# A hybrid encoder block on eight cores: every product in plain float32, marks for four tokens at once, seven DMA slots

## Chip, cores and metric

One Trainium2 chip, all 8 NeuronCores, each with 128 of the 1024 tokens. The metric is the device time of one execution in microseconds, of the slowest core. The engines are TensorE (PE; PEld are its weight loads), VectorE (DVE), ScalarE (ACT), GpSimd (POOL) and SyncE (SP), which issues the DMAs.

## The reference, cut to what matters

One layer: RMSNorm, one wide projection, a convolution branch, an attention branch with low-rank query and keys/values, a merge, and a feed-forward part that picks 16 of 16384 single-neuron experts for each head and token. All data are float32.

```python
n = rms_norm(x, norm_mix_g)
z = n @ w_in            # glu_a, glu_b, q_c, c_kv, k_rope, gate_c, gate_m
y_conv = silu(layer_norm(causal_depthwise_conv31(glu_a * sigmoid(glu_b)))) @ w_pw
y_mla = latent_attention(q_c, c_kv, k_rope)          # 8 heads, block-causal mask
h = x + (sigmoid(gate_c + b0) * y_conv + sigmoid(gate_m + b1) * y_mla) @ w_out
xn = rms_norm(h, norm_ffn_g)
q = xn @ peer_w_q       # 8 heads, two halves of 128
# top 16 keys of 128 for each half, top 16 of the 256 sums, softmax g over them
act = gelu(u_tab[idx] @ xn) * g
h = h + sum_k act[k] * v_tab[idx[k]]
return rms_norm(h, norm_final_g)
```

## The kernel before

Each core makes the keys and values of all 1024 tokens and everything else for its own 128. The experts aren't gathered. The whole table `u_tab` (64 MB) is multiplied with the core's tokens, 32 panels of 512 experts (`hidden`), and a matrix `gmat` [expert, token] holds the softmax weight where a token chose the expert and zero elsewhere; the gelu of the products, turned (`hidden_turned`), times `gmat` gives `weighed`, which is multiplied with the whole table `v_tab`, 32 panels of 4 tiles of 128 experts (`values`). `gmat` is made of marks: for each token one matrix with a one in the row of the first key number and the weight (in two float16 parts) there (`hot1`), one with a one at the second key number (`hot2`), and their product on TensorE (`g`, a job for 4 tokens).

Large weights come as slots of 1 MB (128 x 2048 float32) through a ring of `RING` = 5 slots; a slot is loaded again when `used` says that TensorE is through with it. The slots go in one order, written by hand: 8 for the gated unit (`S_GLU`), 8 for the gates, 4 each for `convout`, `mlaout` and `out`, 8 for the router, 64 of `u_tab` (`S_U`), 64 of `v_tab` (`S_V`).

From the key/value products on, a large product is made of three in a rounded format (fp32r), which the function `split_piece` issues for half a slot (a piece, 128 x 1024): ScalarE copies the piece rounded to `hi_part` (`round_piece`, L911); VectorE or GpSimd takes the remainder, piece minus rounded copy, and writes it over the piece (`take_rest`, L419; `lo_engine` says which engine); TensorE adds hi x hi (L534), hi x lo (L535) and rest x hi (L539). `three` does the same for operands that are made on the chip (L566 to L568): the tokens `xall` (remainder L1174), scores, attend. Their remainders are L1312, L1314, L1290, L1564 and so on. In plain float32 are made the gated unit (L598), the query path, `vup`, the key scores, and the first half of panels 0 to 4 of the up table (`HALF_SPLIT`, `whole_chunks`, L547).

The order of the work on each engine is the order of its function; engines meet at semaphores. `jobs()` lists TensorE's jobs with the PSUM banks that they take and the engine that reads them out; a job waits (`wait_banks`) until the job before it in its banks is read. On VectorE the marks, four tokens x three instructions (`one_hot`, L1546 and L1548, 128x128 each), stand between the remainders of the panels; the selection is turned (`selT`) after panel `SEL_PANEL` = 11, and the jobs `g` follow in panels 12 to 31. On VectorE also stand the depthwise convolution (`convolve`, 31 taps, L1263), the rotation of the queries (L1330 to L1334), the search of the best keys (L1472 and on), `key_numbers` (`pick`, L1519 to L1524), and `weigh` (L1558).

## Time and profile before

| | us |
|---|---|
| median of 3 runs (lowest, highest) | 873.44 (870.95, 874.16) |
| span of the profiled execution, slowest core (core 7) | 865.4 |
| spans of the 8 cores | 848.4 to 865.4 |
| TensorE busy, core 7 | 708.3 (82%) |
| VectorE busy | 755.1 (87%) |
| ScalarE busy | 484.8 (56%) |
| GpSimd busy | 436.6 (50%) |
| moved by DMA | 191 MB, mean 221 GB/s |

The profiled execution is known by its span, from the first to the last instruction of a core; its device time isn't listed apart. Busy is the time in which an engine ran an instruction; a busy TensorE is not at its peak, as matmuls are pipelined and their recorded spans overlap: how fast they follow is read from their starts, best from those of their weight loads (PEld), of which each record has one. A plain float32 matmul shows as two records, a rounded one as one. PEclk is the mean granted clock of TensorE as a share of 2.4 GHz. "Idle before" is what ended an engine's idle time.

### The profile page before, as it was taken

How to read it: one execution, taken by the hardware profiler on the slowest of the kernel's cores; microseconds unless marked ns; L12 is line 12 of the kernel's file. 1: busy time of each engine (PE TensorE's matmuls, PEld its weight loads, DVE VectorE, ACT ScalarE, POOL GpSimd, SP SyncE). 2: the span in 40 equal slices, each digit the busy share in tenths (PEclk: the TensorE clock that was granted, in tenths of full speed). 3: DMA queues.
4: the chain of work that ended last, by engine and by line, in shares of the span. 5: the costliest groups of instructions: out<-in, count | busy, mean ns of one | idle time of the engine just before them, and what ended most of it. 6: DMA issues, size and time to landing. Idle time of an engine off the chain costs nothing.

```text
span 865.3 us, 9470 instructions; the slowest of 8 cores (848.4 to 865.4 us)
## 1 busy us (share of the span) xinstructions
PE 724.5 (84%) x3316; PEld 590.2 (68%) x3316; DVE 752.3 (87%) x1190; ACT 484.4 (56%) x603; POOL 433.6 (50%) x176
## 2 busy tenths in 40 slices
PE   5996694999997899677877777677699999999995
PEld 5996674788885676455756565556588888677774
DVE  2879699554668899999699999999996999999996
ACT  2436554543945864545555556555565666666663
POOL 2364986510365796865555555455443334333331
PEclk9887686789998999887677778867788889999999
DMA  8988571200259888775745465455579999999891
GB/s 264 336 285 234 177 235 57 97 1 1 99 183 302 281 284 290 262 242 195 242 155 190 173 205 200 161 184 198 189 219 317 341 308 306 314 312 302 316 311 64
DMA packets 28639, 191.05 MB, mean 221 GB/s; under 512 B 3336, under 2 KB 3592, under 8 KB 6960
## 3 DMA queue, kind: packets, MB, share of 16 engines
q1 hardware_dynamic: 28592, 190.45, 66.2%
q8 instruction: 26, 0.43, 0.2%
q14 instruction: 21, 0.17, 0.1%
HBM read 189.92 MB, written 0.52 MB: 220 GB/s over the span
## 4 chain that ended last, share of the span: by engine, by line
DVE 68%; PE 14%; ACT 5%; issue 4%; DMA 4%; POOL 4%; SPq 1%; DVEq 0%; ACTq 0%
DVE rest_part L419 25%; DVE hot L1548 13%; DVE hot L1546 7%; DVE conv L1263 6%; DMA wkv<-wkv 2%; PE ps L539 2%; POOL xall_lo L1174 2%; PE ps L534 2%; PE ps L535 2%; DVE a_lo L1564 2%; DVE weighed L1558 2%; PE ps L566 2%; PE ps L568 2%; PE ps L567 2%; ACT hi_part L911 2%
## 5 line engine op out<-in xcount | busy, mean ns | idle before, releaser
L419 POOL TENSOR_TENSOR rest_part<-ring,hi_part 128x1024 fp32r<-128x1024 f32 x144 | 372.7, 2608 | 354.0 <-ACT hi_part L911 353.9
L911 ACT ACTIVATE hi_part<-ring 128x1024 fp32r<-128x1024 f32 x302 | 298.8, 1051 | 44.1 <-PE ps L539 23.4
L419 DVE TENSOR_TENSOR rest_part<-ring,hi_part 128x1024 fp32r<-128x1024 f32 x158 | 294.6, 1890 | 16.2 <-ACT hi_part L911 15.7
L1548 DVE TENSOR_SCALAR hot<-iota,selT 128x128 f16<-128x128 f16 x256 | 126.2, 532 | 0.0
L534 PE MATMUL ps<-hi_part,x_hi 128*128 128x512 f32 x268 | 125.7, 469 | 0.1
L535 PE MATMUL ps<-hi_part,x_lo 128*128 128x512 f32 x268 | 120.7, 450 | 0.0
L539 PE MATMUL ps<-rest_part,x_hi 128*128 128x512 f32 x268 | 98.2, 452 | 21.4 <-DVE rest_part L419 19.6
L534 PE MATMUL ps<-hi_part,a_hi 128*128 128x512 f32 x256 | 107.2, 419 | 0.0
L535 PE MATMUL ps<-hi_part,a_lo 128*128 128x512 f32 x256 | 104.2, 407 | 0.0
L539 PE MATMUL ps<-rest_part,a_hi 128*128 128x512 f32 x256 | 85.2, 416 | 12.0 <-DVE rest_part L419 12.0
L539 PEld LDWEIGHTS ps<-rest_part,x_hi 128*128 128x128 f32 x268 | 59.3, 226 | 40.5 <-DVE rest_part L419 24.1
L1263 DVE SCALAR_TENSOR_TENSOR conv<-u,vec,conv 128x128 f32<-128x128 f32 x240 | 84.3, 423 | 0.0
L1546 DVE TENSOR_SCALAR hot<-iota,selT 128x128 f16<-128x128 f16 x128 | 69.0, 539 | 3.2 <-ACT selT L1132 3.2
L534 PEld LDWEIGHTS ps<-hi_part,x_hi 128*128 128x128 f32 x268 | 61.5, 229 | 14.0 <-issue 1.0
L837 PE MATMUL ps<-hot,hot 128*128 128x128 f16 x256 | 26.1, 264 | 53.1 <-DVE hot L1548 53.1
L535 PEld LDWEIGHTS ps<-hi_part,x_lo 128*128 128x128 f32 x268 | 60.9, 227 | 13.6 <-issue 1.2
L539 PEld LDWEIGHTS ps<-rest_part,a_hi 128*128 128x128 f32 x256 | 49.3, 199 | 30.0 <-DVE rest_part L419 20.6
L1136 ACT ACTIVATE gmat<-ps 128x512 f32<-128x512 f32 x32 | 34.2, 1072 | 52.2 <-PE ps L837 52.2
L837 PEld LDWEIGHTS ps<-hot,hot 128*128 128x128 f16 x256 | 19.7, 118 | 62.5 <-issue 45.5
L1121 ACT ACTIVATE hid<-ps,stat 128x512 f32<-128x512 f32 x32 | 22.0, 688 | 66.4 <-PE ps L539 66.4
L535 PEld LDWEIGHTS ps<-hi_part,a_lo 128*128 128x128 f32 x256 | 51.2, 200 | 9.7
L534 PEld LDWEIGHTS ps<-hi_part,a_hi 128*128 128x128 f32 x256 | 51.2, 200 | 9.7
(250 smaller groups left out, 1116.3 us busy)
## 6 DMA issues: line engine op xcount, KB each, us to landing
ring<-utab SPq DMA_DIRECT2D x64, 1024.0 KB, 5.7
ring<-vtab SPq DMA_DIRECT2D x64, 1024.0 KB, 6.9
ring<-wfront SPq DMA_DIRECT2D x35, 1024.0 KB, 9.1
xall<-xall SPq DMA_DIRECT2D x8, 512.0 KB, 20.2
xtok<-xtok SPq DMA_DIRECT2D x8, 512.0 KB, 8.3
wkv<-wkv SPq DMA_DIRECT2D x1, 1280.0 KB, 21.5
ring<-wfront SPq DMA_DIRECT2D x2, 512.0 KB, 8.6
wq<-wq SPq DMA_DIRECT2D x1, 1024.0 KB, 17.5
```

Of the source, the lines that this page charges most:

```text
L419: eng.tensor_tensor(rest_part[place], ring[place], hi_place(q), ALU.subtract).then_inc(S["lo_" + lo_engine(q)], 1)
L534: mm(to, x_h, hi[:, k, :], start=first, stop=False)
L535: mm(to, x_l, hi[:, k, :], start=False, stop=False)
L539: last = mm(to, x_h, lo[:, k, :], start=False, stop=last_one)
L566: mm(to, a_hi, b_hi, start=first, stop=False)
L837: last = mm(ps[:, 5 + i % 3, t * P:(t + 1) * P], hot2[:, i % 2, t, :], hot1[:, i % 2, part, t, :], start=part == 0, stop=part == 1)
L911: fn(hi_place(q), ring[:, s % RING, q % 2], ACT.Copy).then_inc(S["hi_ready"], 1)
L1121: read_out(fn(hid[:, p, :], ps[:, p % 2, :], ACT.Gelu_apprx_tanh, scale=col(C_HSS)), "hidden", p)
L1136: read_out(fn(gmat[:, :, G_TOK * i:G_TOK * (i + 1)].rearrange("p a t -> p t a"), ps[:, 5 + i % 3, :].rearrange("p (t a) -> p t a", a=P), A ...
L1263: ins = dv.scalar_tensor_tensor(conv[:, c, :], u[:, c, k:k + P], vec[:, w:w + 1], conv[:, c, :], ALU.mult, ALU.add)
L1546: dv.tensor_scalar(hot2[:, i % 2, t, :], iota16[:], selT[:, 1, tok:tok + 1], None, ALU.is_equal)
L1548: ins = dv.tensor_scalar(hot1[:, i % 2, part, t, :], iota16[:], selT[:, 0, tok:tok + 1], selT[:, 2 + part, tok:tok + 1], ALU.is_equal, ALU ...
```

## The change

- `split_piece`, `three`, `take_rest`, `round_piece` and all that they need go: no rounded copy and no remainder anywhere. `whole_chunks` multiplies a slot as it is, 4 products of 128x128 by 128x512; `scores`, `attend` and the key/value products take one product where `three` made three. The 128-column products and the gated unit stay.
- ScalarE then reads out of PSUM what VectorE read with a remainder before (`absorb`, `ckvT`, `probsT`, `vup`, `mT`), one copy each. The remainders of GpSimd go; it keeps the gating and the rotation of the keys.
- `RING` is 7; the first 5 slots are loaded in the same order as before.
- The marks of a job are made by four instructions of 128x512 on broadcast operands (`one_hots`), behind one another on VectorE with nothing between; `SEL_PANEL` is 14, so two jobs `g` follow each of panels 15 to 30.
- The loads of `wqn`, the biases, the rotation tables, `wkT`, `wv` and `gain_out` no longer wait for a job and stand earlier in SyncE's order.

The diff, cut to its core:

```diff
-RING = 5
+RING = 7
-SEL_PANEL = 11
+SEL_PANEL = 14
...
-        def split_piece(q, products):
-            hi = hi_place(q).rearrange("p (k n) -> p k n", k=2)
-            lo = rest_part[:, q // 2 % RING, q % 2].rearrange("p (k n) -> p k n", k=2)
-            wait_hi(pe, q)
-            for k in range(2):
-                x_h, x_l, to, first, last_one = products(k)
-                mm(to, x_h, hi[:, k, :], start=first, stop=False)
-                mm(to, x_l, hi[:, k, :], start=False, stop=False)
-            wait_lo(pe, q)
-            for k in range(2):
-                x_h, x_l, to, first, last_one = products(k)
-                last = mm(to, x_h, lo[:, k, :], start=False, stop=last_one)
-            last.then_inc(S["used"], 1)
...
         for p in range(PANELS):
             wait_banks(pe, "hidden", p)
-            if p < HALF_SPLIT:
-                whole_chunks(S_U + 2 * p, xnT, 0, p % 2)
-            else:
-                split_chunks(S_U + 2 * p, x_hi, x_lo, 0, p % 2)
-            split_chunks(S_U + 2 * p + 1, x_hi, x_lo, 4, p % 2)
+            for half in range(2):
+                whole_chunks(S_U + 2 * p + half, xnT, 4 * half, p % 2)
...
         for i in range(PANELS):
-            pe.wait_ge(S["a_ready"], i + 1)
+            wait_read(pe, "hiddenT", i)
             for n in range(4):
                 a = 4 * i + n
-                split_piece(2 * S_V + a, lambda k: (a_hi[:, i % 2, n, :], a_lo[:, i % 3, n, :], ps[:, 6 + k, :], a == 0,
-                                                    a == TILES - 1))
+                rows = slot_ready(S_V + a // 2)[:, a % 2 * D:(a % 2 + 1) * D]
+                for k in range(2):
+                    last = mm(ps[:, 6 + k, :], weighed[:, i % 3, n, :], rows[:, k * HALF:(k + 1) * HALF], start=a == 0,
+                              stop=a == TILES - 1)
+                last.then_inc(S["used"], 1)
...
-        def one_hot(i):
+        def one_hots(i):
             if i >= 2:
                 wait_job(v, "g", i - 2)
-            for t in range(G_TOK):
-                tok = G_TOK * i + t
-                dv.tensor_scalar(hot2[:, i % 2, t, :], iota16[:], selT[:, 1, tok:tok + 1], None, ALU.is_equal)
-                for part in range(2):
-                    ins = dv.tensor_scalar(hot1[:, i % 2, part, t, :], iota16[:], selT[:, 0, tok:tok + 1],
-                                           selT[:, 2 + part, tok:tok + 1], ALU.is_equal, ALU.mult)
+            group = [P, G_TOK, P]
+            numbers = iota16[:].unsqueeze(1).to_broadcast(group)
+            chosen = [selT[:, k, G_TOK * i:G_TOK * (i + 1)].unsqueeze(2).to_broadcast(group) for k in range(4)]
+            dv.tensor_tensor(same1[:, i % 2], numbers, chosen[0], ALU.is_equal).then_inc(S["same_ready"], 1)
+            dv.tensor_tensor(hot2[:, i % 2], numbers, chosen[1], ALU.is_equal)
+            v.wait_ge(S["same_ready"], i + 1)
+            for part in range(2):
+                ins = dv.tensor_tensor(hot1[:, i % 2, part], same1[:, i % 2], chosen[2 + part], ALU.mult)
             ins.then_inc(S["hot_ready"], 1)
```

What TensorE does in one panel of the down table, before (the turning of the hidden values, then pieces; `hi_part_125` and so on are the places of the rounded copies):

```order
L574 MATMUL ps<-tabs,hid 128x128 x4
L534 MATMUL ps<-hi_part_125,a_hi 128x512
L535 MATMUL ps<-hi_part_125,a_lo 128x512
L534 MATMUL ps<-hi_part_125,a_hi 128x512
L535 MATMUL ps<-hi_part_125,a_lo 128x512
L539 MATMUL ps<-rest_part,a_hi 128x512 x2
```

and now, a whole panel and the next turning:

```order
L445 MATMUL ps<-tabs,hid 128x128 x4
L713 MATMUL ps<-ring,weighed 128x512 x8
L445 MATMUL ps<-tabs,hid 128x128 x4
L713 MATMUL ps<-ring,weighed 128x512 x8
```

Six products of a piece have become two, straight from the ring, and between the four pieces of a panel TensorE has no wait for another engine's copy.

On VectorE one job's marks and the remainder behind them, before (`hot_146` is `hot2`, `hot_145` `hot1`):

```order
L1546 TENSOR_SCALAR hot_146<-iota_147,selT 128x128
L1548 TENSOR_SCALAR hot_145<-iota_147,selT 128x128 x2
L1546 TENSOR_SCALAR hot_146<-iota_147,selT 128x128
L1548 TENSOR_SCALAR hot_145<-iota_147,selT 128x128 x2
L419 TENSOR_TENSOR rest_part<-ring,hi_part_129 128x1024
```

and now, two jobs (`hot_114` is `hot2`, `hot_113` `hot1`):

```order
L1228 TENSOR_TENSOR same_115<-iota_116,selT 128x512
L1229 TENSOR_TENSOR hot_114<-iota_116,selT 128x512
L1232 TENSOR_TENSOR hot_113<-same_115,selT 128x512 x2
L1228 TENSOR_TENSOR same_115<-iota_116,selT 128x512
L1229 TENSOR_TENSOR hot_114<-iota_116,selT 128x512
L1232 TENSOR_TENSOR hot_113<-same_115,selT 128x512 x2
```

Twelve instructions of a job are four, each of four times the elements, and no remainder stands between jobs.

## Rows read from the trace of the kernel before

**Rows 1.** Busy time by stage, core 7: stretch, length, engines, PEclk, DMA share, GB/s
```profile
core 7 of [0, 1, 2, 3, 4, 5, 6, 7], span 865.4 us
...
9.60:316.60 307.00, 266.65 (x1393) 232.87 (x1394) 229.86 (x390) 164.27 (x246) 167.20 (x66) 0.85 0.60 188
316.60:641.90 325.30, 242.77 (x1039) 185.80 (x1038) 314.71 (x635) 176.48 (x193) 188.47 (x76) 0.80 0.60 205
641.90:857.40 215.50, 198.72 (x889) 153.06 (x887) 206.46 (x156) 139.18 (x156) 80.74 (x32) 1.00 0.87 299
```

**Rows 2.** TensorE's waits: waiting line, awaited line, total us, times, longest
```profile
PE ps L837 <- DVE hot L1548: 59.8, 22, 5.5
PE ps L539 <- DVE rest_part L419: 20.0, 5, 9.4
...
PE ps L574 <- DVE qrot L1334: 11.7, 1, 11.7
PE ps L566 <- POOL xall_lo L1174: 6.1, 2, 5.5
```

**Rows 3.** Timeline of VectorE, core 7, one panel of stage V: start, us, instruction
```profile
699.15 3.43 DVE L419 TENSOR_TENSOR rest_part<-ring,hi_part 128x1024 fp32r<-128x1024 f32 x1
702.51 0.68 DVE L1558 TENSOR_TENSOR weighed<-ps,gmat 128x512 f32<-128x512 f32 x1
...
705.98 3.43 DVE L419 TENSOR_TENSOR rest_part<-ring,hi_part 128x1024 fp32r<-128x1024 f32 x1
```

**Rows 4.** Tiles pick and hot: duration ns min/median/max, first and last start
```profile
L1522 DVE TENSOR_TENSOR pick<-pick,best_keyf x2: 4453/4470/4487, 373.7 to 390.3; 128x2048 f32<-128x2048 f32 x2
...
L1548 DVE TENSOR_SCALAR hot<-iota,selT x256: 296/303/2505, 425.3 to 634.6; 128x128 f16<-128x128 f16 x128
```

**Rows 5.** Timeline of weight loads at PEclk 1.00, plain (L547) and rounded
```profile
325.42 0.19 PEld L547 LDWEIGHTS ps<-ring,xnT 128*128 128x128 f32 x1 [0.24 <-issue]
325.85 0.19 PEld L547 LDWEIGHTS ps<-ring,xnT 128*128 128x128 f32 x1 [0.24 <-issue]
...
327.80 0.19 PEld L534 LDWEIGHTS ps<-hi_part,x_hi 128*128 128x128 f32 x1
328.03 0.19 PEld L535 LDWEIGHTS ps<-hi_part,x_lo 128*128 128x128 f32 x1
```

**Rows 6.** Timeline of weight loads at PEclk 0.81, rounded products
```profile
434.05 0.21 PEld L534 LDWEIGHTS ps<-hi_part,x_hi 128*128 128x128 f32 x1
434.31 0.22 PEld L535 LDWEIGHTS ps<-hi_part,x_lo 128*128 128x128 f32 x1
```

**Rows 7.** Timeline of VectorE: convolution steps alone and beside GpSimd
```profile
24.22 7.43 DVE L1263 SCALAR_TENSOR_TENSOR conv<-u,vec,conv 128x128 f32<-128x128 f32 x28
...
113.79 20.52 DVE L1263 SCALAR_TENSOR_TENSOR conv<-u,vec,conv 128x128 f32<-128x128 f32 x42
```

**Rows 8.** Timeline of TensorE: products of one job of marks, one turning
```profile
565.25 0.62 PE L837 MATMUL ps<-hot,hot 128*128 128x128 f16 x8
...
704.60 0.60 PE L574 MATMUL ps<-tabs,hid 128*128 128x128 f32 x4
```

**Rows 9.** Busy time by stretch, core 0
```profile
640.00:700.00 60.00, 60.00 (x248) 50.08 (x247) 46.69 (x46) 39.91 (x45) 22.28 (x9) 0.81 0.96 318
```

**Rows 10.** Busy time by stretch, core 7
```profile
300.00:350.00 50.00, 48.36 (x200) 33.31 (x200) 49.17 (x148) 29.10 (x36) 38.63 (x16) 1.00 0.97 288
...
640.00:700.00 60.00, 57.45 (x257) 43.99 (x257) 53.44 (x45) 41.50 (x48) 26.28 (x10) 1.00 0.99 324
745.00:840.00 95.00, 86.59 (x391) 67.05 (x391) 95.00 (x71) 61.61 (x70) 34.91 (x14) 1.00 0.89 309
...
363.00:368.00 5.00, 0.00 (x0) 0.00 (x0) 4.83 (x11) 0.00 (x0) 1.03 (x1) 0.50 0.03 11
...
376.00:384.00 8.00, 5.89 (x23) 4.53 (x22) 7.93 (x4) 3.79 (x5) 5.79 (x2) 0.81 0.78 265
525.00:533.00 8.00, 4.98 (x19) 3.75 (x18) 8.00 (x10) 4.14 (x5) 7.03 (x3) 0.81 0.72 266
```

More of the change, by code:

```diff
@@ L401, in read_out @@
         ins.then_inc(read_at[name][0], 1)
-    def wait_hi(eng, q):
-        eng.wait_ge(S["hi_ready"], SPLIT_INDEX[q] + 1)
-    def wait_lo(eng, q):
-        which = lo_engine(q)
-        eng.wait_ge(S["lo_" + which], sum(lo_engine(k) == which for k in SPLIT_PIECES if k <= q))
-    def hi_place(q):
-        return hi_part[HI_PLACE[q]][:]
-    def take_rest(eng, q):
-        wait_hi(eng, q)
-        place = (slice(None), q // 2 % RING, q % 2)
-        eng.tensor_tensor(rest_part[place], ring[place], hi_place(q), ALU.subtract).then_inc(S["lo_" + lo_engine(q)], 1)
     def flat(ap):
@@ L452, in _ @@
         load(tabs[:], d["tabs"], S["tabs_in"])
-        for s in range(1, RING):
+        for s in range(1, 5):
             slot(s)
@@ L476, in _ @@
         token_rows(3, KT)
-        slot(KC)
-        slot(KC + 1)
-        wait_job(sp, "qlat")
+        load(wqn[:], d["wqn"], S["wqn_in"])
         load(gate_bias[:], d["gate_bias"], S["bias_in"])
@@ L546, in whole_chunks, with whole_panel @@
                 c = first_chunk + k
-                last = mm(ps[:, bank, :], lhs[:, c, :], w[:, k, :], start=c == 0, stop=c == KC - 1)
+                last = mm(ps[:, bank, :], lhs[:, c, :], w[:, k, :], start=not started and c == 0, stop=c == KC - 1)
             used(last)
-        def two_chunks(q, hi, lo, c, bank, started=False):
-            split_piece(q, lambda k: (hi[:, c + k, :], lo[:, c + k, :], ps[:, bank, :], not started and c + k == 0,
-                                      c + k == KC - 1))
-        def split_chunks(s, hi, lo, first_chunk, bank, started=False):
-            for n in range(2):
-                two_chunks(2 * s + n, hi, lo, first_chunk + 2 * n, bank, started)
-        def split_panel(s, hi, lo, bank, started=False):
-            for half in range(2):
-                split_chunks(s + half, hi, lo, 4 * half, bank, started)
-        def three(to, a_hi, a_lo, b_hi, b_lo, first, last_one):
-            mm(to, a_hi, b_hi, start=first, stop=False)
-            mm(to, a_lo, b_hi, start=False, stop=False)
-            return mm(to, a_hi, b_lo, start=False, stop=last_one)
+        def whole_panel(s, lhs, bank, started=False):
+            for half in range(2):
+                whole_chunks(s + half, lhs, 4 * half, bank, started)
         def turned(bank, tiles):
@@ L690, in scores @@
                 for m in range(LC):
-                    three(to, qlatT_hi[:, m, h, :], qlatT_lo[:, m, h, :], ckvT_hi[:, m, cols], ckvT_lo[:, m, cols], m == 0, False)
-                last = three(to, qext_hi[:, h, :], qext_lo[:, h, :], kext_hi[:, cols], kext_lo[:, cols], False, True)
+                    mm(to, qlatT[:, m, h, :], ckvT[:, m, cols], start=m == 0, stop=False)
+                last = mm(to, qext[:, h, :], kext[:, cols], start=False, stop=True)
             done(last)
@@ L698, in _ @@
                 wait_read(pe, "ckvT", m, g)
-        pe.wait_ge(S["ext_lo_ready"], 2)
+        for g in range(2):
+            wait_read(pe, "qrot", g)
+            wait_read(pe, "krot", g)
+        pe.wait_ge(S["mask_in"], 32)
         scores(0)
@@ L728, in _ @@
                     for t in range(KT):
[L729 to L730 removed]
+                        last = mm(ps[:, 6 + m, 0:2 * P], kvs[:, t, feats], probsT[:, t, :], start=t == 0, stop=t == KT - 1)
                     done(last)
@@ new lines, in _ @@
+        gated(0, KC)
+        wait_read(pool, "kv", KT - 1)
+        pool.wait_ge(S["rope_in"], 32)
+        one, two = halves(kvs[:, :, LORA:KV])
+        cos, sin = rope_all[:, 0], rope_all[:, 1]
+        t1, t2 = key_turn[:, 0], key_turn[:, 1]
+        tt(t1, one, cos, ALU.mult)
+        tt(t2, two, sin, ALU.mult).then_inc(S["krot_step"], 1)
+        pool.wait_ge(S["krot_step"], 1)
+        tt(halves(krot)[0], t1, t2, ALU.subtract).then_inc(S["krot_step"], 1)
+        pool.wait_ge(S["krot_step"], 2)
@@ L1212, in _ @@
+        tt(t1, one, sin, ALU.mult)
+        tt(t2, two, cos, ALU.mult).then_inc(S["krot_step"], 1)
+        pool.wait_ge(S["krot_step"], 3)
+        tt(halves(krot)[1], t1, t2, ALU.add).then_inc(S["krot_ready"], 1)
     @block.vector
@@ L1454, in _ @@
         inverse(col(C_HSS), col(C_HSS), D, "hvar_ready")
-        for n in range(2, 4):
-            rests(2 * S_ROUTER + 4 * n)
         def best_of_heads(h):
```

413 lines of the change are left out of this document (79 added, 334 removed).

## The prediction

> **What bounds the kernel now.** I read the spans, then busy time by stage, then what TensorE waits for, then one panel's worth of VectorE. The slowest core is core 7 with 865.4 us [rows 1]; the two dies stand alike. That is 8.0 us under the median of 873.44 us; I make the sum against the span and add 8.0 for what lies around it.
>
> Three stages [rows 1]. Projections, attention and router run from the first product at 9.6 us to 316.6 (TensorE busy 266.7 of 307.0 us). The up table, stage U, 32 panels, ends at 641.9 (TensorE 242.8 of 325.3, VectorE 314.7). The down table, stage V, 32 panels, ends at 857.4 (VectorE 206.5 of 215.5). In stage U TensorE waits 59.8 us for the marks of L1548 and 20.0 for remainders of L419 [rows 2]. In stage V a panel of VectorE is 6.83 us, from one slow remainder at 699.15 to the next at 705.98: four remainders, of which this one takes 3.43 us, a weighing of 0.68 and the remainder of the weighed values [rows 3]. A mark took 0.30 us at the median and 2.5 at worst, with GpSimd at work on its own remainders [rows 4]. So from 316.6 us on VectorE, slowed by GpSimd, sets the time and TensorE follows. The change takes the remainders off both.
>
> **What a product costs.** A plain float32 product is two records on TensorE; their weight loads start 0.43 us apart at granted clock 1.00, 0.86 us for 512 columns. The three rounded ones start 0.23 apart, 0.69 us together [rows 5]. So plain costs TensorE 0.17 us more. At granted clock 0.81 the rounded ones are 0.26 apart, 0.79 together [rows 6]; the plain one has no row of 512 columns there. Bounds: 0.86 if it doesn't slow, 0.86/0.8125 = 1.06 if it scales; I take 1.06, as its 0.43 is two passes of 512 at 2.4 GHz with nothing to spare, where the rounded 0.23 has some. So 0.81 costs a plain product 23% and the rounded ones 15%.
>
> **Front (to 316.6 us): 0.** TensorE pays: gates 32 products at 0.81, 32 x 0.27 = 8.6; key and value 64 of 320 columns at 0.81, 0.16 more each, 10.4; scores 48 x 0.17 at full clock or 0.27 = 9.6; attend 64 of 256 columns, 0.07 each, 4.4; conv, mlaout and out 48 x 0.17 = 8.2; router 5.4. Sum 46.6. It is paid back by waits: of the 40.4 us idle, 11.7 before L1334 and 6.1 before L1174 [rows 2], and nearly all of the 22.6 in smaller waits (for L944's copies, merged, qlatT_lo), have their cause in remainders or in VectorE beside GpSimd: a convolution step took 0.265 us alone (28 in 7.43) and 0.49 beside GpSimd (42 in 20.5) [rows 7], 84 of the slow ones lie before the rotation, 19 us. Gone: about 37. The matmuls that ran at clock 0.50 after those waits give some 9 more, and 3 us of other waits stay. So U starts where it did. Bounds: 37 us later if each wait moves to another (below), 15 earlier if the key/value products hide. The load order changes too: wqn and the small tables go ahead of two ring loads, gain_out before the panels instead of behind the marks; all these land tens of us before use, and the start is in order as before. Nothing.
>
> **Stage U: -85.** 32 x 8 x 0.86 = 219.9; the first panels' queries and key scores 2.3; eight mark products span 0.62 us and overlap the next by 0.16 [rows 8], 32 jobs x 0.5 = 16; selT and two turns 1.4. Sum 240 for 325.3.
>
> Hidden beneath: the marks, now four instructions of 512 elements for twelve of 128. The trace has none such. Nearest: 0.68 us for 128x512 [rows 3]; 128x2048 with a broadcast beside GpSimd 4.47 [rows 4], 1.12 per 512. I take 0.68, GpSimd being idle: 2.7 us a job, 5.4 a panel, under TensorE's 6.9. If the cover fails see D. The retrieval ahead of them reached its last multiplication at 390.3 us, remainders between [rows 4]; now it has VectorE to itself and ends at about 402, held by the exponential behind panel 11 (316.6 + 12 x 6.9 + 2); selT is due behind panel 14, 422. No wait. ScalarE loses its rounding and keeps 0.7 us a panel, 2.1 more for two marks' copies.
>
> **Stage V: +18.** 219.9 plus 30 turns of 0.44 (0.60 less the overlap) [rows 8] = 233.4 for 215.5. VectorE keeps a weighing of 0.68 in 7.3 us.
>
> **Transfers: 0.** A panel is 2.1 MB in 6.87 us, 305 GB/s. Core 7 drew 324 from 640 to 700 us, core 0 318 [rows 9, 10], all eight at once, and there are seven slots for five. Bound: 309 GB/s, the mean of core 7 later, is enough as well; at 290 it would be 0.4 us a panel, 24 us in all.
>
> **Tail: 0.** 8.0 us from the last product to the span's end, on other engines.
>
> 865.4 - 85.3 + 18 = 798, with 8.0: **806 at full clock**.
>
> **The clock.** Core 7 was at 1.00 from 300 to 350 us with TensorE 97% busy, nearly half the products of the panels there plain, and from 745 to 840 [rows 10]. But it was at 0.81 by 376 and still at 533, just after TensorE had stood still at the lower level, 1.2 GHz (363 to 368) [rows 10]; cores 0 to 5 were also at 0.81 from 640 to 700 us [rows 9], cores 6 and 7 not. One such stretch is 160 us; at 0.81 a product-bound 160 us does what 130 did: 30 us. The changed kernel has hardly any standstill of TensorE after 60 us, so fewer stretches than the two of cores 0 to 5; but no core was spared one, and the slowest of eight counts. I take one: **832 + 4 = 836 us is the forecast**.
>
> The Trainium skill ("TensorE: Matmul & The Clock Gate", "Part 1: The HAM clock gate") says that three cores of a die in dense matmuls bring the die to 13/16, and it stays there while the load lasts. Rows 10 speak against it at 300 to 350 and 745 to 840 us, rows 9 for it at 640 to 700. By that rule the time would be C's below.
>
> **The rivals.**
> A. No stretch: 806. For: 745 to 840 us, dense and at 1.00 on all cores. Against: each core had one.
> B. Two, as cores 0 to 5: 866.
> C, the other side: stages U and V at 0.81 throughout. Their 473 us of TensorE work grow by 0.222: +105, **911, slower by 4%**. It decides from 67/105, 64% of the two stages at 0.81; in the kernel before it was half on six cores. For: dense work on all cores at once is what the change makes of these stages. Against: rows 10.
> D. The marks bound: at 1.12 us an instruction two jobs take 9.0, and they start only when the pair before is used up, so 2.1 us late in 16 panels: 34, which is 840 at full clock and up to 870.
> E. Waits in the front move instead of going: up to 37 us, 843 at full clock. Speaks against it that the engines that were late lose a third of their work there.
> F. The change doesn't make TensorE the bound: then L419's place would be held by something of 1.17 us in 6.87 on VectorE; there is only the 0.68. Excluded.
>
> **The numbers.** Forecast 0.32, A 0.25, B 0.18, C 0.15, D and E 0.10. The range, 800 to 900, leaves out the best of A and most of C. About 0.5% of the time, 4 us, is what a measurement tells from none. Faster: forecast, A, half of B, most of D and E, 0.66; same, from B, 0.07; slower: C, and stretches longer than B's, 0.27.
>
> **What would show it.** Right: TensorE over 95% busy from 100 us on, weight loads 0.43 apart at 1.00; U near 240 us and V near 233 where the clock is 1.00; hardly a wait before the mark products (L699 of the new code); GpSimd under 5%, VectorE under 40%; U's start within 6 us of 316. Wrong: panels of 8.4 us through both tables (C); waits for hot1 (D); waits for ring loads; the forecast itself if the slowest core shows none or two stretches.

## The result and the profile after

The changed kernel took 767.92 and 767.65 us in the two executions in which no core left the full clock, for 870 to 874 of the kernel before; the ratio is 0.882 with a 95% interval of 0.8771 to 0.8869. The prediction of 836 us, with a range of 800 to 900, was too high by 68. The two other executions took 794.16 and 796.84 us (the median of all four is 781.04), each because one pair of neighbouring cores (6 and 7, then 0 and 1) took 792 to 795 at a mean clock of 0.96 while the others took 764 to 766; the ratio leaves these out, and the experiments come back to them.

The page of the profiled execution, slowest core 0: busy time by engine, granted clock by fortieths of the span, the chain that ended last, and the costliest groups of products and marks (busy us, mean ns, idle before and what ended it).

```profile
span 766.1 us, 6587 instructions; the slowest of 8 cores (764.6 to 766.1 us)
...
PE 747.7 (98%) x2536; PEld 402.2 (53%) x2536; DVE 271.9 (35%) x717; ACT 153.8 (20%) x251; POOL 20.4 (3%) x22
...
PEclk9999999999999999999999999999999999999999
...
PE 97%; DMA 1%; ACT 0%; SPq 0%; DVE 0%; issue 0%; DVEq 0%; ACTq 0%
...
L434 PE MATMUL ps<-ring,xnT 128*128 128x512 f32 x576 | 251.9, 594 | 0.4 <-ACT xnT L861 0.4
L713 PE MATMUL ps<-ring,weighed 128*128 128x512 f32 x512 | 224.9, 592 | 0.0
...
L1228 DVE TENSOR_TENSOR same<-iota,selT 128x512 f16<-128x512 f16 x32 | 22.0, 687 | 59.8 <-PE ps L699 42.4
L1232 DVE TENSOR_TENSOR hot<-same,selT 128x512 f16<-128x512 f16 x64 | 41.1, 683 | 0.0
```

The same three stages as in [rows 1], now core 0, up to the start of U, of V and to the last product; the columns are as there.

```profile
9.00:286.80 277.80, 276.14 (x1105) 178.93 (x1106) 117.83 (x365) 90.45 (x170) 20.24 (x18) 1.00 0.65 218
286.80:524.70 237.90, 237.90 (x801) 114.17 (x800) 129.26 (x312) 57.78 (x72) 0.00 (x0) 1.00 0.84 279
524.70:758.10 233.40, 233.40 (x634) 108.99 (x632) 20.73 (x30) 0.69 (x1) 0.00 (x0) 1.00 0.80 265
```

And all that TensorE waited for on that core, which answers to [rows 2]:

```profile
PE ps L469 <- DMA ring<-wfront: 9.6, 2, 8.9
PE ps L445 <- DVE h_own L1126: 0.4, 1, 0.4
PE ps L434 <- ACT xnT L861: 0.4, 1, 0.4
```

TensorE works without a gap from its first data to its last product; VectorE has fallen from setting the pace to 35%. Between the profiled executions the span goes from 865.4 to 766.1 us, and the stages make up all of it: the front 307.0 to 277.2 from the first product at 9.6 us, so that U starts 29.8 us earlier (286.8 for 316.6), U 325.3 to 237.9 (-87.4), V 215.5 to 233.4 (+17.9), and 8.0 us behind the last product as before. So there are two things to explain: why the front gained 30 us where no gain was forecast, and why the clock stayed at 1.00. A stretch, below, is a spell at the granted clock 0.81, which lasts some 160 us.

### The profile page after: what moved, and what is told of

The parts are those of the page before. It is cut to its first block, busy times and chain, and to the rows that moved or that the text cites. A ratio compares the mean times of both kernels' runs of the same rounds, so it can differ in the third digit from the quotient of the medians.

```text
span 766.1 us, 6587 instructions; the slowest of 8 cores (764.6 to 766.1 us)
## 1 busy us (share of the span) xinstructions
PE 747.7 (98%) x2536; PEld 402.2 (53%) x2536; DVE 271.9 (35%) x717; ACT 153.8 (20%) x251; POOL 20.4 (3%) x22
## 4 chain that ended last, share of the span: by engine, by line
PE 97%; DMA 1%; ACT 0%; SPq 0%; DVE 0%; issue 0%; DVEq 0%; ACTq 0%
PE ps L434 41%; PE ps L713 29%; PE ps L469 5%; PE ps L487 4%; PE ps L596 4%; PE ps L556 4%; PE ps L445 3%; PE ps L699 2%; PE ps L557 2%; DMA ring<-wfront 1%; PE ps L580 1%; PE ps L494 1%; PE ps L655 0%; PE ps L529 0%; PE ps L606 0%; PE ps L509 0%
## 5 line engine op out<-in xcount | busy, mean ns | idle before, releaser
L434 PE MATMUL ps<-ring,xnT 128*128 128x512 f32 x576 | 251.9, 594 | 0.4 <-ACT xnT L861 0.4
L713 PE MATMUL ps<-ring,weighed 128*128 128x512 f32 x512 | 224.9, 592 | 0.0
L434 PEld LDWEIGHTS ps<-ring,xnT 128*128 128x128 f32 x576 | 107.7, 190 | 127.3 <-issue 127.3
L713 PEld LDWEIGHTS ps<-ring,weighed 128*128 128x128 f32 x512 | 94.9, 190 | 108.1 <-issue 108.1
L469 PE MATMUL ps<-xgain,ring 128*128 128x158 f32 x256 | 38.9, 317 | 9.6 <-DMA ring<-wfront 9.6
L469 PEld LDWEIGHTS ps<-xgain,ring 128*128 128x128 f32 x256 | 38.2, 206 | 10.0 <-DMA ring<-wfront 8.9
L1232 DVE TENSOR_TENSOR hot<-same,selT 128x512 f16<-128x512 f16 x64 | 41.1, 683 | 0.0
L487 PE MATMUL ps<-wkv,xall 128*128 128x320 f32 x128 | 34.6, 432 | 0.0
L556 PE MATMUL ps<-ckvT,qlatT 128*128 128x512 f32 x64 | 30.1, 592 | 0.0
L434 PE MATMUL ps<-ring,nown 128*128 128x512 f32 x64 | 28.5, 599 | 0.0
```

What stands on the lines that cost most here:

```text
L434: last = mm(ps[:, bank, :], lhs[:, c, :], w[:, k, :], start=not started and c == 0, stop=c == KC - 1)
L469: last = mm(ps[:, t, part * OWN:(part + 1) * OWN], w[:, c, part * P:(part + 1) * P], xgain[:, c, :], start=c == 0, stop=c == KC - 1)
L487: last = mm(ps[:, 1 + t % 5, 0:KV], xall[:, t, c, :], wkv[:, c, :], start=c == 0, stop=c == KC - 1)
L556: mm(to, qlatT[:, m, h, :], ckvT[:, m, cols], start=m == 0, stop=False)
L713: last = mm(ps[:, 6 + k, :], weighed[:, i % 3, n, :], rows[:, k * HALF:(k + 1) * HALF], start=a == 0, stop=a == TILES - 1)
L1232: ins = dv.tensor_tensor(hot1[:, i % 2, part], same1[:, i % 2], chosen[2 + part], ALU.mult)
```

## The experiments

Twelve kernels ran, on two chips: marks12, pauses, front_rounded, before_again, ring5, gp_load, pauses_short and round_v on one; front_kv, after_again, wake and gp_front on the other. The kernel before took 869 to 873 us in the median beside each. Since the clock makes its own differences, kernels are compared below by cores that show the same clock, and a median is given beside them.

**The kernel before, again (before_again).** No edit.

> The kernel before once more, for its clock. If the 0.81 stretches belong to the kernel, they come at the same places as in the profile shown (from about 24 us in the gated unit on six cores, 373 to 535 on all, 560 to 720 on six), within 20 us. If they are chance or belong to the chip that it ran on, they come elsewhere or not at all, with the time at 870 all the same where VectorE paces it.

It took 871.12 us, the slowest core's span 868.4, so 2.7 us lie around the span. The clock's stretches moved: core 7, at 0.81 in the gated unit in the profile of before, was at 1.00 there, and other cores changed places too. So where a stretch falls isn't fixed by the program, and the total stays at 870 whichever core has how many: with VectorE setting the pace the kernel before was nearly blind to TensorE's clock.

**Only router and tables plain (front_rounded).** Projections, attention and output keep their rounded copies and remainders; the marks stay twelve instructions and the slots five. VectorE's remainders between the marks are gone with the rest:

```
 def is_split(q):
-    first_panels = 2 * S_U <= q < 2 * S_U + 4 * HALF_SPLIT
-    return q >= 2 * S_GATE and not (first_panels and (q // 2 - S_U) % 2 == 0)
+    return 2 * S_GATE <= q < 2 * S_ROUTER
...
```

> The kernel before with only the router and both tables in plain float32 (no rounded copies of the normed activations or of the weighed values; marks still twelve instructions, five slots); projections, attention and output stay rounded with their remainders. Theory (TensorE, paced before by VectorE and GpSimd, now paces itself; the front gives 30 us, stage U 87, stage V costs 18): the plain router is some 5 us of TensorE more and less waiting, so U starts between 308 and 320 us against 286.8 with everything plain; then U 238 and V 233 at full clock, span 790 to 800. If the 0.81 stretches follow TensorE's standstills, the front keeps its stretch (0.81 from about 24 us, TensorE waits on) while the tables, which have no standstill, show 1.00 or at most what is left over of the front's stretch. Rival (the rounded format itself, or the remainders on VectorE and GpSimd beside it, brings the clock down): 0.81 in the front, none from U's start on. Rival (dense plain products on all cores bring it down, and the run after the change was lucky): 0.81 in U and V, up to 900 us.

The median was 824.03 us and the fastest run 801.94; the cores whose clock held in the tables took 795.5 to 799.4 us. Stretches of core 0, to the start of U and into it, and the first and last copy out of a panel (tile hid, ScalarE):

```profile
9.00:318.70 309.70, 256.16 (x1361) 215.68 (x1362) 210.00 (x402) 144.86 (x226) 133.92 (x56) 0.91 0.57 188
...
L1099 ACT ACTIVATE hid<-ps,stat x32: 687/687/690, 325.7 to 557.4; 128x512 f32<-128x512 f32 x32
```

The first panel is out at 325.7 us for 293.8 in the changed kernel; from there to the last both take 231.7 and 231.6. So on a core without a stretch the front's edit is worth 32 us and the tables' edit the rest, and the two add up. With a stretch in the front it is worth 3: core 4, at 0.81 from 24 us on, had its first panel out at 323.1 us here, and core 4 of after_again, below, at 320.6. Cores 2 and 3 had 0.81 from 277 us on for 155 us, nearly all of it in plain products with no remainder beside them; in the front, rounded, cores 0 and 1 were at 1.00 in the gated unit and the others at 0.81. So neither the format nor the remainders of VectorE and GpSimd decide by themselves which clock is granted. On core 0, in full clock, TensorE still waited as in the kernel before:

```profile
PE ps L569 <- DVE qrot L1309: 21.1, 1, 21.1
PE ps L561 <- POOL xall_lo L1149: 11.4, 3, 5.6
...
PE ps L561 <- ACT kvs L939: 6.9, 1, 6.9
```

This run also shows what the same marks cost VectorE once GpSimd is idle. The tile `hot`, in the kernel before (core 7) and here (core 0):

```profile
L1546 DVE TENSOR_SCALAR hot<-iota,selT x128: 235/244/2503, 423.9 to 634.2; 128x128 f16<-128x128 f16 x128
...
L1513 DVE TENSOR_SCALAR hot<-iota,selT x256: 302/309/316, 404.8 to 546.0; 128x128 f16<-128x128 f16 x128
L1511 DVE TENSOR_SCALAR hot<-iota,selT x128: 243/249/256, 404.6 to 545.6; 128x128 f16<-128x128 f16 x128
```

The medians are the same (for L1548 see [rows 4]); what is gone are single marks of up to 2.5 us. The 384 marks took 196.4 us in the kernel before and 100.1 here.

**Key and value products plain too (front_kv).** On top of front_rounded, xall and wkv go unrounded into the products; ScalarE's rounding and GpSimd's remainders of them are gone.

```
-            pe.wait_ge(S["xall_hi_ready"], t + 1)
-            pe.wait_ge(S["xall_lo_ready"], t + 1)
+            pe.wait_ge(S["xall_in"][t], 16)
...
-                last = three(ps[:, 1 + t % 5, 0:KV], xall_hi[:, t % 3, c, :], xall_lo[:, t, c, :], ...
+                last = mm(ps[:, 1 + t % 5, 0:KV], xall[:, t, c, :], wkv[:, c, :], start=c == 0, stop=c == KC - 1)
```

> The kernel with rounded front and plain router and tables (798 us on cores without a stretch in the tables, the router's tables' first panel copied out at 325.7 us) with one part more made plain: the key/value products, so that ScalarE rounds no activations and GpSimd makes no remainders of them. Theory (the front's 30 us are waits for remainders and for VectorE beside GpSimd, most of them ahead of the attention): the waits for xall_lo (11.4 us) and kvs (6.9) go and the convolution on VectorE runs alone sooner, so that the wait for qrot (21.1) shrinks too; the plain products cost TensorE no more than the rounded ones at 320 columns; first panel out at 300 to 312 us, 775 to 785 in all. Rival (the lateness is VectorE's by its own remainders, not GpSimd's): the waits move to qrot, first panel at 320 to 326, 792 to 800.

The median was 811.88 us, the fastest run 794.57. The first panel is out at 319.4 us on core 0 and 313.0 on core 4. Core 4 is the fair comparison, since its front went through the same clocks in both kernels: 323.1 in front_rounded, so 10 us earlier. Core 0 gained 6 although it had a stretch here, from 104 to 264 us, and none in front_rounded. That lies between the two expectations (300 to 312, or 320 to 326), and so do the 786 to 792 us of cores 0, 1, 4 and 5 (775 to 785, or 792 to 800). The waits for xall_lo and for most of kvs went; the wait for the rotated queries stayed. Waits of TensorE, core 0, and VectorE's group of convolution steps from 88 to 150 us:

```profile
PE ps L569 <- DVE qrot L1276: 20.0, 1, 20.0
...
PE ps L611 <- ACT kvs L921: 1.3, 1, 1.3
```

```profile
L1205 DVE SCALAR_TENSOR_TENSOR conv<-u,vec,conv 128x128 f32<-128x128 f32 x67 | 37.7, 636 | 0.0
```

**GpSimd loaded in the front of the changed kernel (gp_front).** Twelve idle subtractions behind the gated unit and twelve behind the key rotation:

```
+        def idle(first, end):
+            for k in range(first, end):
+                if k:
+                    pool.wait_ge(S["idle_step"], k)
+                tt(idle_out[first > 0][:], nown[:], nown[:], ALU.subtract).then_inc(S["idle_step"], 1)
```

ScalarE waits for the first twelve before its first gate and for all of them before the first softmax. Neither wait cost anything on core 4: the twelfth ends at 86.8 us and the first gate comes at 109.2, behind TensorE; the last ends at 128.7, before the queries are there.

> The changed kernel with twelve subtractions of 1024 float32 elements on GpSimd behind the gated unit and twelve behind the key rotation, as many as the remainders that it made there before; nothing uses their results, and ScalarE waits for them before the first gate and before the first softmax. Theory (the front was late because VectorE's convolution runs slowly beside GpSimd): a convolution step of 128 elements takes 0.45 to 0.65 us for the 0.27 that the fastest take now, the rotated queries come 15 to 25 us later than at 105.1 us, TensorE waits for them and the first panel of stage U is out at 305 to 320 us for 293.8, 780 to 795 on a core that stays at 1.00. Rival (the front's 30 us come from the products themselves or from ScalarE's and VectorE's own rounding, not from GpSimd): convolution steps as now, the first panel out before 297, 766 to 770.

The timeline of VectorE of this kernel, core 4, with the same two blocks of convolution steps that the changed kernel has at 69.51 and 90.54 us:

```profile
79.25 21.31 DVE L1030 SCALAR_TENSOR_TENSOR conv<-u,vec,conv 128x128 f32<-128x128 f32 x56
...
102.63 33.01 DVE L1030 SCALAR_TENSOR_TENSOR conv<-u,vec,conv 128x128 f32<-128x128 f32 x42
```

and of the changed kernel, core 0:

```profile
69.51 14.75 DVE L1017 SCALAR_TENSOR_TENSOR conv<-u,vec,conv 128x128 f32<-128x128 f32 x56
...
90.54 12.59 DVE L1017 SCALAR_TENSOR_TENSOR conv<-u,vec,conv 128x128 f32<-128x128 f32 x42
```

The 42 steps take 33.0 us beside the twelve subtractions (105 to 129 us) and 12.6 without them. They aren't all slower. Beside the subtractions (first row) VectorE gets through about one step for each subtraction of 1.9 us; behind them (second row) 27 steps take 6.8 us; and the steps of the first window last 2.05 us at the median, against 0.34 recorded for most others. The rows count the convolution's instructions alone (columns: length, TensorE, its weight loads, VectorE, ScalarE):

```profile
105.00:128.70 23.70, 0.00 (x0) 0.00 (x0) 23.70 (x13) 0.00 (x0) 0.81 0.50 161
128.70:135.50 6.80, 0.00 (x0) 0.00 (x0) 6.80 (x27) 0.00 (x0) 0.56 0.18 64
...
L1030 DVE SCALAR_TENSOR_TENSOR conv<-u,vec,conv x14: 340/2047/2049, 104.4 to 128.7; 128x128 f32<-128x128 f32 x14
```

The fair partner is core 4 of after_again, the changed kernel at 0.81 from 20 to 180 us like this one. There the rotated queries come at 118.0 us, here at 137.6: 20 us later, as expected (15 to 25). TensorE waits for them:

```profile
PE ps L446 <- DVE qrot L1079: 12.7, 1, 12.7
```

The first panel is out at 332.6 us for 320.6, 12 us later, as much as TensorE waits. Core 0, at 1.00 up to 60 us, waited 13.4 us for the queries and 6.0 for kvs. This shows the mechanism by itself: work on GpSimd whose results nothing uses makes VectorE late and TensorE wait. The whole runs were far slower, with a median of 847.37 us and one of 927.26: all 24 pairs of the six runs had at least one stretch, so no core was left to test the 780 to 795 us expected at full clock.

**GpSimd loaded in stage U (gp_load).** Two such subtractions behind each of panels 0 to 27.

```
+        for p in range(28):
+            wait_read(pool, "hidden", p)
+            for k in range(2):
+                ...
+                tt(idle_out[:], h_own[:], h_own[:], ALU.subtract).then_inc(S["idle_step"], 1)
```

> The changed kernel with work for GpSimd that nothing uses: behind each of panels 0 to 27 of stage U it makes two subtractions of 1024 float32 elements, as two remainders of before. Theory (GpSimd beside VectorE slows VectorE, and that set the pace before): the marks, 0.68 us an instruction now, take 1.5 to 3 us wherever a subtraction lies beside them, a set of four tokens 4.5 us or more for 2.4, the retrieval ahead of them takes its multiplications with the two broadcasts 4 us for 2.3, and TensorE, which never waited for marks, waits at the mark products: stage U 15 to 60 us longer, with standstills of TensorE and 0.81 behind them as a further 30. Rival (the work that VectorE itself did on remainders was the burden, GpSimd only did its own share): marks stay at 0.68, U stays at 238 and the time within 1% of 767.

VectorE's groups from 290 to 540 us, core 0, and TensorE's waits:

```profile
L1241 DVE TENSOR_TENSOR hot<-same,selT 128x512 f16<-128x512 f16 x64 | 61.4, 998 | 0.0
L1238 DVE TENSOR_TENSOR hot<-iota,selT 128x512 f16<-128x512 f16 x32 | 43.8, 1370 | 0.0
...
L1212 DVE TENSOR_TENSOR pick<-pick,best_keyf 128x2048 f32<-128x2048 f32 x2 | 6.2, 3078 | 0.1
```

```profile
PE ps L700 <- DVE hot L1241: 5.3, 8, 3.2
```

In the mean marks went from 0.68 to 1.0 and 1.37 us (the median stays at 0.68, the longest took 2.38), the broadcast multiplication from 2.29 to 3.08, and TensorE waits for marks again. But the cores at full clock took 773 to 777 us, 9 us more and not 15 to 60; the median was 808.64. VectorE had room to be late in: it is busy for 129 us of the 238 of stage U in the changed kernel.

How much of the 87 us of stage U was GpSimd's doing no run shows by itself, but the rows allow an estimate. VectorE was busy for 314.7 us there [rows 1]. The marks took 96 us more than in front_rounded. VectorE made 44 of the remainders, in 65.0 us for 54 at the 1.22 of round_v below (GpSimd made 76), and eight sums of candidates and two multiplications took some 17 more than in front_rounded. That is 124 us lost beside GpSimd and 65 spent on remainders of its own. Without the first VectorE would have had some 190 us of work, less than TensorE's 242.8; without the second alone some 250, still more. So by this estimate GpSimd was the larger part of what held stage U.

**Twelve marks for four tokens (marks12).** The changed kernel with the loop of before in one_hots:

```
+            for t in range(G_TOK):
+                tok = G_TOK * i + t
+                dv.tensor_scalar(hot2[:, i % 2, t, :], iota16[:], selT[:, 1, tok:tok + 1], None, ALU.is_equal)
+                for part in range(2):
...
-            dv.tensor_tensor(same1[:, i % 2], numbers, chosen[0], ALU.is_equal).then_inc(S["same_ready"], 1)
```

> The changed kernel with the marks made as before, twelve instructions of 128 elements for four tokens. Theory: the marks were slow before because GpSimd worked beside them; with GpSimd idle each should take 0.15 to 0.3 us, 2 to 3.6 us for four tokens, two sets in 4 to 7 us under a panel of 7.8, so the time stays within 1% of 781/767 and the four-token form is no part of the gain. Rival (the four-token form is what took the marks off the path): twelve marks take over 3.9 us a set, TensorE waits at the mark products again, up to 2 us in each of 16 panels, 30 us longer.

The cores at full clock took 764 to 767 us, the best run 768.48 for 767.65 of the changed kernel; the median, with stretches in it, was 795.27. A mark takes 0.25 to 0.31 us, the two sets of twelve in a panel some 6.3 us, under the panel's 7.8. The marks for four tokens at once are no part of the gain.

**Five slots (ring5).**

```
-RING = 7
+RING = 5
```

> The changed kernel with five slots in the ring for seven. Theory (transfers were never the bound: 305 GB/s are needed in U, more was drawn before): the same, 767 within 0.5%. Rival (seven slots carry the front over the spell when transfers of activations and tables run beside the ring): TensorE waits for ring slots in the front, 5 to 15 us, and a stretch at 0.81 behind it, up to 800.

764.0 to 766.2 us on cores at full clock (median 794.78), and the same 9.6 us of waiting for the first load. The slots are no part of the gain either.

**Standstills (pauses, pauses_short).** Behind panels 8, 16 and 24 TensorE waits until ScalarE has made sixteen (or three) chained copies; sixteen are 11.4 us of waiting, three 2.8.

```
             if p in (8, 16, 24):
+                pe.wait_ge(S["pause"], (8, 16, 24).index(p) + 1)
```

> The changed kernel with three standstills of TensorE put into stage U: behind panels 8, 16 and 24 TensorE waits until ScalarE has made sixteen chained copies of 512 elements, some 12 to 15 us each. Everything else is the same. Theory (a stretch at 0.81 follows a standstill of TensorE): three standstills cost 36 to 45 us by themselves, and behind each the clock falls to 1.2 GHz for a few us and then stays at 0.81 for a long stretch, on many cores: with one stretch of 160 us, 30 us more; with all of U and V at 0.81 behind the first, up to 80 more: 835 to 890 us in all. Rival (the clock is a matter of what the other engines do beside it, or of the number format, or chance): behind the pauses the clock returns to 1.00 after a few us and the time is 767 + 36 to 45 + at most 6, 805 to 818.

> The kernel with three standstills again, each three copies long for sixteen: TensorE stands still for some 3 us for 11.4. Theory: the time lost standing is 9 us, 776 in all; a stretch at 0.81 needs a standstill, but how long a one is not known: if 3 us are enough, all cores fall behind the first as they did after 11.4 us, 30 us more (806), and some have two stretches. Rival (only a long standstill does it): clock 1.00 but for one short record at each gap, 776 to 782, and the kernel is no more at risk than without pauses.

With the long ones the four runs took 889 to 954 us, two of them beyond the 890 that the theory allowed. The three waits themselves are 34 us, which would be 800; the cores stand at 828 to 837, 857 to 862, 886 to 888, and 938 to 952, in steps of some 28 us for the first three. Stretches of core 4 in the profiled run (887.8 us), between the first and second standstill, behind the third, and behind that:

```profile
402.00:458.00 56.00, 56.00 (x124) 24.39 (x123) 11.65 (x24) 9.30 (x12) 0.00 (x0) 0.81 0.69 241
...
572.00:628.00 56.00, 56.00 (x184) 26.98 (x183) 24.87 (x41) 13.63 (x17) 0.00 (x0) 0.81 0.62 217
```

In that run six of the eight cores were at 0.81 after the first standstill. The other two, cores 0 and 1, had just had a stretch, and fell after the second; only cores 4 and 5 fell again after the third. With three copies the median was 835.41 us, 29 above the 806 expected, for a standing time of 8 us, and of 24 pairs of cores in six runs 6 were spared, 11 had one stretch and 7 two. On the same chip marks12 and ring5, with no standstill, had 19 stretches in 36 pairs. So standstills bring stretches at 0.81, long ones more surely than short ones, and that part of the theory holds; for the short ones the counts lean that way and are no proof.

**The changed kernel again (after_again)** and **with five products of zeros ahead of its first data (wake).**

```
+        pe.wait_ge(S["wake"], 1)
+        for k in range(5):
+            mm(ps[:, 7, :], wake[:, 0:P], wake[:], start=True, stop=True)
```

> The changed kernel once more, to count how often a pair of cores falls to 0.81 behind the first product: theory (each pair draws it by itself at the first rise of the clock, about one in two): of the 24 pairs of six runs 8 to 16 take 792 to 795 us, the others 764 to 766, and hardly a run is without one. If it goes by the chip or the hour, none or all.

> The changed kernel with five products of zeros, 512 columns each, on TensorE while it waits for its first data (it stands from 0 to 9.6 us). Theory (the stretch is drawn when the clock rises out of a standstill): the rise then comes under the products of zeros; if those draw too little to bring the fall, the pairs stay at 1.00 and all runs take 766 to 770; if the draw comes with the first rise whatever is multiplied, or with the load that follows, as many pairs fall as without them, with the slowest core at 792 to 796. The products themselves cost 0 to 2 us.

On this chip no run of the changed kernel was free: 20 of 24 pairs had a stretch, two of them two, and the median was 799.03 us, for 873.19 of the kernel before beside it. The count exceeded the 8 to 16 expected; with 2 of 16 pairs in the first four runs and 19 of 36 on the other chip, how often it comes isn't the kernel's alone. The products of zeros did not keep the clock up: 20 of 32 pairs had at least one stretch, from some 22 us or from 200 us on in the profiled run, some pairs two or more; no run was under 796.9, the median was 823.72 and one run took 896.27. In after_again cores 0 and 1 were at 1.00 at the start and fell at 197 us, in the middle of TensorE's work without a gap (its one wait of note up to there is for the first load, at 9 us). Stretches of core 0:

```profile
180.00:197.00 17.00, 17.00 (x62) 10.83 (x61) 3.06 (x5) 12.48 (x19) 0.00 (x0) 1.00 0.00 1
197.00:210.00 13.00, 13.00 (x34) 6.41 (x33) 0.69 (x1) 1.62 (x2) 0.00 (x0) 0.83 0.78 242
...
216.00:286.80 70.80, 70.09 (x176) 33.83 (x175) 5.32 (x10) 9.50 (x22) 0.00 (x0) 0.81 0.81 237
```

At 192 us attention's products of 256 and 128 columns give way to 16 of 512 columns, with four small ones between. So a standstill is not necessary: my theory that a stretch needs one fell here. That TensorE's load rises at both places is seen, not shown to be the cause (the scores, of 512 columns too, had run before at 1.00), and why one pair of cores falls and its neighbours don't stays open. The same core gives the price of a plain product of 512 columns at 0.81, which no row of the kernel before had: weight loads 0.53 us apart for the 0.43 of [rows 5].

```profile
300.09 0.22 PEld L434 LDWEIGHTS ps<-ring,xnT 128*128 128x128 f32 x1 [0.30 <-issue]
300.62 0.22 PEld L434 LDWEIGHTS ps<-ring,xnT 128*128 128x128 f32 x1 [0.30 <-issue]
```

Core 4 of after_again had its one stretch in the front, where core 7 of the kernel before had it. Its stretch, and the whole front from the first data to the start of U:

```profile
20.00:180.00 160.00, 160.00 (x606) 110.45 (x606) 90.56 (x293) 52.10 (x105) 21.84 (x14) 0.81 0.63 209
...
9.00:313.60 304.60, 302.34 (x1105) 194.04 (x1106) 117.77 (x365) 90.86 (x170) 27.22 (x18) 0.90 0.61 200
```

U starts at 313.6 us there, for 286.8 at full clock.

**A faster one (round_v).** With VectorE idle in stage V, every second row tile of the down table is rounded again, its remainder on VectorE and nothing on GpSimd:

```
+                    for x in (a_hi, a_lo):
+                        for k in range(2):
+                            mm(ps[:, 6 + k, :], x[:, i % 2, n // 2, :], hi_part[j % 3][:, k * HALF:(k + 1) * HALF], start=False,
+                               stop=False)
+                    pe.wait_ge(S["lo_ready"], j + 1)
...
+            dv.tensor_tensor(rest_part[:, (S_V + j) % RING, 1], ring[:, (S_V + j) % RING, 1], hi_part[j % 3][:],
+                             ALU.subtract).then_inc(S["lo_ready"], 1)
```

> A try for a faster kernel: the changed kernel with every second row tile of the down table (64 of 128) rounded with its remainder as before: the rounding on ScalarE, the remainder on VectorE, none on GpSimd. The V panel goes from 7.30 us (8 x 0.86 + 0.44) to 4 x 0.86 + 12 x 0.23 + 0.44 = 6.64, 316 GB/s; VectorE has two remainders of about 1.17 us alone, one of 512 elements and a weighing in it, 3.7 us. Theory (with GpSimd idle VectorE holds this beneath TensorE): stage V 212 for 233 us, 746 us in all for 767. Rivals: the transfers don't give 316 GB/s with all eight cores at it, TensorE waits for the ring and stands still, 746 to 767 and 0.81 behind it; or ScalarE's rounding waits for a place and V stays at 233 or over.

VectorE's groups in stage V, core 4, and what TensorE waited for there:

```profile
L1294 DVE TENSOR_TENSOR rest_part<-ring,hi_part 128x1024 fp32r<-128x1024 f32 x64 | 77.8, 1217 | 0.0
```

```profile
PE ps L723 <- DVE a_lo L1301: 1.8, 1, 1.8
```

Each remainder took 1.21 to 1.22 us. The 3.43 of [rows 3] was the longest of the kernel before: its 158 remainders on VectorE took 1.21 us at the median and 1.87 in the mean. No transfer was waited for, and stage V took 215 us, from 525.6 to 740.8, for 212 expected and 233 before. Cores at full clock took 745 to 749 us for 764 to 766, cores with one stretch 773 to 777 for 792 to 795. Every run had a stretch on some pair: the median was 778.04 us, and 794.78 for ring5, which ran beside it. So like for like it is 17 us or more faster than the changed kernel. Its ratio to the kernel before is 0.8912 (0.8833 to 0.8992), with the stretches in it.

## Why the prediction was wrong

**What bounds the kernel.** Held. VectorE, slowed by GpSimd, set the time in the tables, and with both relieved TensorE is at 98% and 97% of the chain that ended last.

**Stages U and V.** Held: 240 forecast and 237.9 measured, 233.4 and 233.4. The mark was 0.68 to 0.69 us, the transfers (279 and 265 GB/s with the clock at 1.00) were never waited for, the tail was 8.0 us. Rivals D and F are out.

**"Front (to 316.6 us): 0".** This step failed, by 30 us. What it says of waits was right: 37 us of them were to go, and TensorE's idle time went from 40.4 to 1.7 us. "TensorE pays 46.6" was right as well, at the clock that it was worked out for: 266.7 busy, 46.6 more and 9 less make 304.3 us and U's start 316.6, and core 4 of after_again, at 0.81 from 20 to 180 us, was busy for 302.3 and started U at 313.6. What failed is the clock: the sum kept core 7's stretch of the old front (24 to 180 us) in the new one, inside the 307.0 us that it started from and in the surcharges at 0.81. The profiled run had no stretch, and its front takes 276.1 us of TensorE: 9.5 more than before, not 37.6. The gated unit, not edited, shows the same thing alone: 240 of its products take 34.0 us for 37.8.

Before the change that clock cost nothing. Core 0 of the kernel before had no stretch in its front (1.00 while it worked, the lower level of 0.50 after its waits). The same columns, for the whole front and a piece of it:

```profile
9.00:317.60 308.60, 251.63 (x1388) 220.38 (x1389) 233.94 (x390) 163.17 (x246) 162.41 (x66) 0.90 0.58 187
...
107.00:163.00 56.00, 34.94 (x187) 28.99 (x186) 53.51 (x83) 25.76 (x39) 31.01 (x17) 0.79 0.42 127
```

Against it the changed front's TensorE work is 24.5 us more, and its idle time 55.3 less (57.0 to 1.7): again -31. And this core reached U within 1.5 us of core 7, which was at 0.81 or below from 24 to 180 us. That was the sign to be read: if two cores at different clocks end a stage together, TensorE doesn't set it, and the second row says who does, VectorE, 53.5 of 56 us busy. The end of such a stage is then TensorE's whole work at its new clock, 276 us at 1.00 or 302 with a stretch, and not the old end plus a difference. Why VectorE was late is shown in part: GpSimd's work alone brings the rotated queries 20 us later and the first panel 12 (gp_front), and without the key/value remainders the first panel comes 10 earlier (front_kv). How the rest divides among the remainders and copies of attention, output and router stays open.

**"Add 8.0 for what lies around it".** Mis-sized: it is 1.8 us after (767.92 less 766.1) and 2.7 in before_again. The 8.0 was mostly the distance between the profiled execution and others.

**"I take one" (the clock, 30 us).** The price was right: a stretch is 160 us and costs 27 to 29. The number was not, and it was counted on top of the one that the front already held. So 836 is the time of a slowest core with two stretches: with the 8.0 and the small terms put right it is 825, and the runs of the changed kernel in which a pair had two took 823.93 and 824.67. With one stretch the kernel takes 794 to 801, with none 768. The mechanism that I gave, standstills, is half of it: pauses shows that they bring stretches, after_again that stretches come without them. That the runs compared had none is luck of the draw, 2 of the 10 executions of the changed kernel. The "no core was spared one" of rival A's counterargument was drawn from a kernel full of standstills. Plain at 0.81 was taken as 1.06 us and is 1.05. The "832 + 4" of the forecast's last line has no working; 806 and 30 give the same 836.

**The rivals.** A was called "no stretch, 806", but with the front's old clock in it: less 6 for what lies around the span, 3 in the front and 2 in U it is 795, the executions with one stretch (794.16 and 796.84). The outcome without any, 768, stood in no rival. B would be three stretches and did not come in the ten executions. E is out: no wait moved. C, both tables at 0.81 throughout, stayed out. The rule of the Trainium skill that stood beside it ("TensorE: Matmul & The Clock Gate", "Part 1: The HAM clock gate"), three cores of a die in dense matmuls and 13/16 for as long as the load lasts, is contradicted by this case: in the profiled run all eight cores ran float32 products from 9 to 758 us at mean clocks of 0.996 to 0.998, and where 0.81 came in the changed kernel it came by pairs of cores and ended after some 160 us under the same load. The range that ended at 800 was meant to leave out the best of A; with the front's stretch taken for fixed it left out 768 too.

Added up: the front's stretch 27 and the rest of the front 3, the second stretch 30, around 6, U and tail 2 make the 68 us.

## What to carry to other kernels

Where an engine other than the one that you price sets a stage, don't add the price to the stage's end: compute the whole work of the engine that will set it, at each clock that it may get, and compare. A spell of low clock that hid behind another engine before is otherwise carried along, and counted twice if you then add one. Two cores of one program that differ in clock and finish a stage together tell who sets it. Taking work off a helper engine may be worth more than the work. An estimate for the whole kernel before: GpSimd beside it cost VectorE 96 us on the marks and 99 on its own 158 remainders (291.6 us for 193 at 1.22), 195 in all, while GpSimd's 144 remainders at 1.22 would have cost VectorE 176. Once VectorE is free again, some rounding on it alone is cheap and pays (745 us for 765). And keep TensorE from standing still: a stretch, which costs 28 us, may follow a wait of 3.

## What was unexpected of the hardware

In the changed kernel the granted clock fell by pairs of neighbouring cores (0 and 1, 2 and 3, 4 and 5, 6 and 7), not by die, for 155 to 163 us each in the profiled runs (187 on one pair), in plain products as in rounded ones. It came to 2 of 16, 19 of 36 and 20 of 24 pairs in three sets of runs without added standstills, the last on another chip than the second. At 1.00 all pairs can finish the whole kernel with TensorE 98% busy, 747.7 us of 766.1.

Beside a float32 subtraction of 1024 elements on GpSimd (1.89 us) VectorE got through about one convolution step of 128 elements, where it does some seven alone: 13 steps in 23.7 us, then 27 in 6.8. Marks show it too, 0.68 us at the median with GpSimd at work and without, but up to 2.38 with it. So a mean (0.79 us for 0.30 a step) hides that most instructions are untouched and a few last about as long as the one beside them.
